# Decoder layer on eight cores: pacing of weight casts, separate buffers for unread search output, and a new plan

### Which function is being tuned?

```python
z = x @ w_in
b_gate, c_gate, u, q, k, v, qi, ki, wi, gates = split(z)
y_a = b_gate * causal_depthwise_conv(c_gate * u, conv_w)
ki = layer_norm(ki)
# indexer: for each query block of 128
score = einsum(wi, relu(qi . ki)) * idx_scale, causal
sel = top_k(score, 256)                    # 256 keys per query
y_b = softmax attention over the selected keys (8 heads, 2 kv heads, dim 64)
proj = einsum(stack(y_a, y_b), w_branch)
mix = sum_branch(sigmoid(gates) * proj) @ w_o
h = layer_norm(ALPHA * x + mix)
x = layer_norm(ALPHA * h + square(relu(h @ w_up)) @ w_down)
```

### Which lines change?

Four things. The bisection steps write their unread elementwise output as bytes into buffers of their own (`spill`, one for each engine). VectorE's lies over `dturn`, so its steps and the transposes into `dturn` wait for each other; ScalarE's shares its place with a later gate buffer, whose load waits for the last ScalarE step. The wait for the transposing DMA moves from the first search step of a tile to its mask. The 30 casts are held back by another list of events: the 4 of `w_o` by steps of tile 3's search, the 10 of `w_down` by steps of tiles 4 to 6 or 7, and the 16 of `w_up` by steps of tiles 6 to 13 (12 casts), by the indexer of pair 7 (3) and by tile 15's first step (1); before, `w_down` went by one step for each tile and `w_up` by the convolution's matmuls. The load of `w_p` waits for the last two mask DMAs, and the first three `w_dn` loads for merge matmuls as well. With these and altered cost figures the plan is drawn anew, with new `LEAD` and `NUDGE` tables, so the order of the work on all engines differs.

```diff
+PRE_AFTER = [("pool", ("bis", 3, it)) for it in (0, 2, 4, 6)] + [("pool", ("bis", i, it)) for i in (4, 5) for it in (1, 4, 7)]
+PRE_AFTER += [("pool", ("bis", 2 * p + t, it)) for p in range(3, 7) for it, t in ((1, 0), (4, 1), (6, 0), (8, 1))]
+PRE_AFTER += [("pe", ("ixb", 7, kc, 3)) for kc in range(3)] + [("pool", ("bis", 15, 0))]
 def pre_after(n):
-    if n < 4:
-        return "pool", ("bis", 3, n)
-    if n < 14:
-        return "pool", ("bis", n, 5)
-    return "pe", ("cc", (n - 14) // 4, (n - 14) % 4)
+    return PRE_AFTER[n]
@@ wdn_after
     if q < 3:
-        return [("ixb", 7, 3, 3)]
+        return [("ixb", 7, 3, 3), ("pp", 0, q)]
@@ parts_of
-        if it == 0 and i >= 4:
-            after.append(("sp", ("mk", i - 2)))
@@
-        part("dve", 0.3 + 0.6 * 0.128 * (u[1] + 1), [("pool", ("bis", u[1], NIT - 1))])
+        part("dve", 0.3 + 0.6 * 0.128 * (u[1] + 1), [("pool", ("bis", u[1], NIT - 1)), ("sp", ("mk", u[1] - 2) if u[1] > 3 else ("mk", -1))])
@@
-        part("sp", 0.6, [("dve", ("mask", i))] + free, lag=2.5, mb=0.033 * (i + 1))
+        part("sp", 0.6, [("dve", ("mask", i))] + free, lag=2.2, mb=0.042 * (i + 1))
@@
-        part("pool", 1.1, all_on("dve", masks_all()), lag=2.0, mb=2.7)
+        part("pool", 1.1, all_on("dve", masks_all()) + all_on("sp", [("mk", 14), ("mk", 15)]), lag=2.0, mb=2.7)
@@
-LEAD = {'bis': -1336, 'cb': -1296, 'cc': -971, ...
+LEAD = {'bis': 2921, 'cb': 789, 'cc': -2308, ...
-NUDGE = {('at', 0, 0): 6040, ('at', 0, 1): 3430, ...
+NUDGE = {('at', 0, 0): 7776, ('at', 0, 1): 5904, ...
@@ declare
+    k.spill = [at(o * KB, "spill%d" % e, [S], BYTE) for e, o in enumerate((164, 182))]
@@ act_program, bis
             if it == 0:
                 act.wait_ge(*dve.at(("tab", i_)))
-                if i_ > 3:
-                    act.wait_ge(*k.mk_in[0].at(("in", i_ - 2)))
-            nc.scalar.activation(out=k.junk[0][:, 0:n], in_=k.score[2 * (p % 2)][:, 0:n], func=AF.Sign, bias=sm[:, 8:9], scale=1.0,
+            nc.scalar.activation(out=k.spill[0][:, 0:n], in_=k.score[2 * (p % 2)][:, 0:n], func=AF.Sign, bias=sm[:, 8:9], scale=1.0,
@@ dve_program, bis
-                if i_ > 3:
-                    v.wait_ge(*k.mk_in[1].at(("in", i_ - 2)))
+            v.wait_ge(*done.at(turned))
+            v.wait_ge(*done.at(counted))
+            counted = ("cnt", i_, it)
-            nc.vector.tensor_scalar(out=k.junk[1][:, 0:n], in0=k.score[2 * (p % 2) + 1][:, 0:n], scalar1=sm[:, 8:9], scalar2=0.0,
+            nc.vector.tensor_scalar(out=k.spill[1][:, 0:n], in0=k.score[2 * (p % 2) + 1][:, 0:n], scalar1=sm[:, 8:9], scalar2=0.0,
@@ dve_program, mask
+            if i_ > 3:
+                v.wait_ge(*k.mk_in[e].at(("in", i_ - 2)))
@@ dve_program, dn
+            v.wait_ge(*done.at(counted))
+            turned = ("rden", m, hp)
@@ pool_program, w_p
+            for i in (14, 15):
+                p.wait_ge(*k.mk_in[i % 2].at(("in", i)))
@@ sp_program, gl, q < 4
                 sp.wait_ge(*pe.at(("ixb", 7, 3, 3)))
+                sp.wait_ge(*act.at(("cnt", 14, NIT - 1)))
```

More of the change, by code:

```diff
@@ L8 @@
 BF16 = mybir.dt.bfloat16
+BYTE = mybir.dt.uint8
 ALU = mybir.AluOpType
@@ L507, in parts_of @@
         elif q < 4:
-            after.append(("pe", ("ixb", 7, 3, 3)))
+            after += [("pe", ("ixb", 7, 3, 3)), ("act", ("bis", 14, NIT - 1))]
         part("sp", 0.55, after, lag=2.0, mb=0.28)
@@ L572 @@
 AFTER_PAIRS = (("attention", (1,)), ("gates", ()), ("convolution", ()))
-LEAD = {'bis': -1336, 'cb': -1296, 'cc': -971, 'const': 311, 'cu': 65, 'cw': -2259, 'dn': -1004, 'down': 1078, 'dw': 1116, 'ga': 878, 'gb': -1115, 'gl': 2324, 'gs': 3830, 'gw': 519, 'hT': 503, 'hr': 981, 'ixa': 330, 'ixb': -301, 'ixe': 1924, 'k': -1034, 'ki': 811, 'kit': 1773, 'kn': 341, 'l2': -731, 'l3': 1033, 'lh': -769, 'ln': 702, 'lq': -4, 'lqi': -6, 'mask': -437, 'mk': 1341, 'nb': -524, 'pp': -1, 'pre': 4376, 'pv': -671, 'q': 403, 'qi': 1182, 'range': -2782, 'rl': 406, 'sc': -108, 'up': -9, 'v': 170, 'warm': 2148, 'wdn': -361, 'wo': -50, 'wup': -1183, 'xr': -890, 'ym': -2000}
+LEAD = {'bis': 2921, 'cb': 789, 'cc': -2308, 'const': 404, 'cu': 2335, 'cw': -2902, 'dn': -1336, 'down': 861, 'dw': 1002, 'ga': 3134, 'gb': 237, 'gl': 4262, 'gs': 2140, 'gw': 2366, 'hT': 535, 'hr': 675, 'ixa': 1540, 'ixb': -810, 'ixe': 5417, 'k': 931, 'ki': 3991, 'kit': 5765, 'kn': 792, 'l2': 2638, 'l3': 722, 'lh': -1043, 'ln': 2565, 'load': 2, 'lq': 2, 'lqi': 589, 'mask': 2755, 'mk': -2535, 'nb': 2362, 'pp': -1372, 'pre': 4816, 'pv': 883, 'q': 769, 'qi': 1722, 'range': 1177, 'rl': 902, 'sc': 1030, 'up': 7, 'v': 2885, 'warm': 5497, 'wdn': 4157, 'wo': -52, 'wup': 436, 'xl': 1, 'xr': -3475, 'ym': -3355}
@@ L574 @@
 SAME_SHAPE = 0
 SWITCH_US = 0.12
-NUDGE = {('at', 0, 0): 6040, ('at', 0, 1): 3430, ('at', 0, 2): 2215, ('at', 0, 3): 1048, ('at', 1, 0): -2928, ('at', 1, 1): -3952, ('at', 1, 2): -2370, ('at', 1, 3): -5003, ('at', 2, 0): 2075, ('at', 2, 1): 5460, ('at', 2, 2): 1170, ('at', 2, 3): 210, ('at', 3, 0): 1061, ('at', 3, 1): 4361, ('at', 3, 2): 347, ('at', 3, 3): -655, ('c', 0): -5584, ('c', 1): 161, ('c', 2): -965, ('c', 3): 64, ('g', 0): 31, ('g', 1): -1597, ('g', 2): -2132, ('g', 3): -2149, ('g', 4): -122, ('g', 5): 11, ('g', 6): -214, ('g', 7): -756, ('ix', 1): 6074, ('ix', 2): 7457, ('ix', 3): 3263, ('ix', 4): -330, ('ix', 5): 3911, ('ix', 6): 2901, ('ix', 7): -189, ('kp', 0): 3147, ('kp', 1): 1438, ('kp', 2): 859, ('kp', 3): 71, ('pp', 0): -1950, ('pp', 1): 167, ('pp', 2): -997, ('pp', 3): 6, ('qp', 0): 1976, ('qp', 1): 215, ('qp', 2): -247, ('qp', 3): -5372, ('vp', 0): 5946, ('vp', 1): -333, ('vp', 2): -36, ('vp', 3): -1655, ('wo', 0): -5, ('wo', 1): 16, ('wo', 2): -21, ('wo', 3): -2}
+NUDGE = {('at', 0, 0): 7776, ('at', 0, 1): 5904, ('at', 0, 2): 3836, ('at', 0, 3): 1725, ('at', 1, 0): -5593, ('at', 1, 1): -7948, ('at', 1, 2): 6541, ('at', 1, 3): 638, ('at', 2, 0): 8102, ('at', 2, 1): 1238, ('at', 2, 2): 3627, ('at', 2, 3): 1476, ('at', 3, 0): -3347, ('at', 3, 1): -314, ('at', 3, 2): -1223, ('at', 3, 3): -4268, ('c', 0): -4325, ('c', 1): 4742, ('c', 2): -4730, ('c', 3): -3467, ('g', 0): 645, ('g', 1): -2091, ('g', 2): -77, ('g', 3): -4507, ('g', 4): -566, ('g', 5): -1544, ('g', 6): -4142, ('g', 7): -1815, ('ix', 1): 8092, ('ix', 2): 6953, ('ix', 3): 5010, ('ix', 4): 639, ('ix', 5): 5533, ('ix', 6): 2577, ('ix', 7): 241, ('kp', 0): 5345, ('kp', 1): 2023, ('kp', 2): -628, ('kp', 3): -2059, ('pp', 0): -5430, ('pp', 1): -700, ('pp', 2): -1181, ('pp', 3): 1846, ('qp', 0): 4973, ('qp', 1): 1386, ('qp', 2): -2260, ('qp', 3): -8416, ('vp', 0): 5054, ('vp', 1): -5669, ('vp', 2): -1281, ('vp', 3): -3497, ('wo', 0): 3018, ('wo', 1): 422, ('wo', 2): -3, ('wo', 3): 15}
@@ L1186, in residual @@
             nc.vector.bn_stats(out=k.st[t % 2][:, half * 6:(half + 1) * 6], in_=r[:, half * 512:(half + 1) * 512]).then_inc(*done.on(("st" + name, t)))
+    turned, counted = ("rden", -1), ("cnt", -1)
     for u in units:
```

### What does the profiler show before the change?

One profiled execution on the slowest core, in us unless ns is written; L12 is line 12 of the kernel. 1 busy time (PEld: TensorE's weight loads), 2 busy tenths in 40 slices (PEclk: granted clock), 3 DMA queues, 4 the chain that ended last, 5 costly groups with the idle time before them and its releaser, 6 DMA issues.

```text
span 1092.5 us, 20492 instructions; the slowest of 8 cores (1083.4 to 1092.5 us)
## 1 busy us (share of the span) xinstructions
PE 1045.8 (96%) x6674; PEld 457.7 (42%) x6674; DVE 676.6 (62%) x1196; ACT 500.2 (46%) x693; POOL 338.2 (31%) x793
## 2 busy tenths in 40 slices
PE   7999999999989889999988999999999999999997
PEld 3445343433334333433333444444444444444443
DVE  1679859886878898889959666544224422442243
ACT  1768868886977864874503553402320132003200
POOL 6375555553421551014437443501001100110011
PEclk9999999999999999999999999999999999999998
DMA  9831466967565559984496855843432243214011
GB/s 140 140 68 26 77 142 157 184 134 164 132 160 91 88 97 159 153 253 159 146 316 195 298 201 174 285 139 116 154 117 78 74 176 136 78 62 170 1 59 39
DMA packets 51943, 151.28 MB, mean 138 GB/s; under 512 B 21664, under 2 KB 21920, under 8 KB 45728
## 3 DMA queue, kind: packets, MB, share of 16 engines
q1 hardware_dynamic: 44544, 114.70, 32.5%
q0 software_dynamic: 7296, 35.28, 21.0%
HBM read 147.32 MB, written 49.28 MB: 180 GB/s over the span
## 4 chain that ended last, share of the span: by engine, by line
PE 80%; issue 6%; DVE 4%; POOL 4%; DMA 3%; ACT 2%; DVEq 0%; POOLq 0%; ACTq 0%; SPq 0%
PE psum L877 41%; PE psum L1039 20%; PE psum L979 5%; PE psum L1013 5%; PE psum L962 3%; PE psum L932 3%; PE psum L950 2%; DMA w_qi<-w_qi 1%; DMA w_o<-w_o_b 1%; DVE ptile L1332 1%; POOL tk L1506 1%; ACT ptile L1105 1%; DMA maskT<-junk 1%; DVE cacc L1380 1%; PE psum L921 1%
## 5 line engine op out<-in xcount | busy, mean ns | idle before, releaser
L877 PE MATMUL psum<-mT,wup 128*128 128x512 bf16 x1024 | 223.8, 379 | 0.4 <-ACT rt L1156 0.4
L1039 PE MATMUL psum<-w_dn,upT 128*128 128x512 bf16 x1024 | 221.7, 379 | 0.0
L1156 ACT ACTIVATE rt<-psum 128x512 bf16<-128x512 f32 x128 | 76.3, 597 | 248.1 <-PE psum L877 243.1
L1105 ACT ACTIVATE ptile<-psum 128x1024 bf16<-128x1024 f32 (+3 forms) x160 | 136.3, 893 | 65.9 <-PE psum L962 65.4
L1039 PEld LDWEIGHTS psum<-w_dn,upT 128*128 128x128 bf16 x1024 | 100.2, 98 | 120.6
L877 PEld LDWEIGHTS psum<-mT,wup 128*128 128x128 bf16 x1024 | 99.8, 98 | 119.5 <-issue 0.6
L1422 DVE TENSOR_TENSOR upT<-rt 128x512 bf16<-128x512 bf16 x128 | 58.6, 462 | 136.3 <-ACT rt L1156 135.9
L1459 POOL TENSOR_SCALAR mv<-mv 128x1 f32<-128x1 f32 (+1 forms) x36 | 15.9, 443 | 382.6 <-DVE mv L1174 382.4
L877 PE MATMUL psum<-xT,w_gs 128*128 128x512 bf16 x512 | 123.2, 387 | 0.5 <-ACT sgs L1131 0.4
L1182 DVE SCALAR_TENSOR_TENSOR xr<-xr,psum 128x512 f32<-128x512 f32 x64 | 43.6, 681 | 124.2 <-PE psum L1039 115.0
L1311 DVE TENSOR_SCALAR_CACHE_REDUCE junk<-score,tk 128x512 bf16<-128x512 f32 (+6 forms) x70 | 107.8, 1540 | 19.0 <-POOL tk L1502 10.3
(11 more groups left out here) (112 smaller groups left out, 1263.2 us busy)
## 6 DMA issues: line engine op xcount, KB each, us to landing
wup<-w_up_b SPq DMA_DIRECT2D x32, 1024.0 KB, 5.0
g_scr<-sgs SPq DMA_DIRECT2D x32, 512.0 KB, 5.5
sgr<-g_scr SPq DMA_DIRECT2D x32, 512.0 KB, 4.6
w_up_b<-w_up POOLq DMA_DIRECT2D x16, 512.0 KB, 7.5
xr<-x SPq DMA_DIRECT2D x16, 512.0 KB, 5.7
h_scr<-nn SPq DMA_DIRECT2D x16, 512.0 KB, 5.6
xr<-h_scr SPq DMA_DIRECT2D x16, 512.0 KB, 3.3
out<-nn SPq DMA_DIRECT2D x32, 256.0 KB, 2.8
```

The lines of the kernel that those rows point to most:

```text
L877: i = nc.tensor.matmul(p, w(c), x[:, c, :], start=(c == 0), stop=(c == n - 1))
L1039: i = nc.tensor.matmul(b.f32, k.upT[f][:, t * 128:(t + 1) * 128], k.w_dn[f // 4][:, f % 4, half * 512:(half + 1) * 512], start=(f == 0), s ...
L1105: nc.scalar.activation(out=k.ptile[:, a % RING, :, 0:n], in_=ps.both(u + (0,), n), func=AF.Exp, scale=0.125).then_inc(*done.on(("exp", m, ...
L1156: nc.scalar.activation(out=k.rt[n % 3], in_=ps.of(u).f32, func=AF.Relu).then_inc(*done.on(u))
```

### How long did it take before?

| | |
|---|---|
| median of 3 runs | 1103.86 us (1099.26 to 1291.08) |
| profiled execution, its own time | 1093.78 us |
| its span, slowest of 8 cores | 1092.5 us (1083.4 to 1092.5) |
| TensorE busy | 1045.8 us, 96% |
| VectorE / ScalarE / GpSimd busy | 62% / 46% / 31% |
| granted TensorE clock, by core | 0.988 to 0.996 |

### Did it help?

The edit cost 3.6% of the run time.

The changed kernel takes 1141.64 us (median of 3 runs), against 1103.86 us before: the ratio is 1.036, with a 95% interval of 1.028 to 1.044. It is slower by about 40 us. The forecast was 1095 us. Each of the two medians includes one run far above the others (1291.08 and 1284.4 us), and the ratio is that of the other runs.

What follows compares the result with a forecast made beforehand. TensorE was taken as the bound, with 46.7 us idle in 1092.5. Gains of 3, 2 and 2 us, some 7 us, less perhaps 1 us of new waits, took about 1101 us to 1095 us, range 1084 to 1107.

Steps and rivals of the forecast that it cites:

- the forecast's own rival: Casts among earlier masks delay transposes, an in-order engine and TensorE behind: 8 us lost, no gain, 1109 us; over 2% slower: 0.03.
- the stretch of the last masks: At 350 to 450 us, without the w_up casts, last masks land sooner: about a third of the idle time back, 3 us.
- searches no longer delayed before 350 us: Before 350 us, the first search step no longer waits for the mask DMA: 2 us won.
- the same bytes are moved, now beside the searches of earlier tiles: The w_up casts move beside earlier tiles' searches with unchanged bytes; no cost was put in the sum for this.
- the new plan may order the merge better: At 550 to 600 us, the turn to the merge: about 2 us of the 7.7 us of TensorE's idle time won.
- That the buffers of their own cost nothing: In the search steps, the byte output and added waits on VectorE's own older operations should cost nothing visible.

### Why was the prediction wrong?

**What bounds the kernel** was read rightly: TensorE, with 46.7 us of idle time in 1092.5. The conclusion was one-sided. Little idle time means that little can be won, but nothing in it limits what can be lost. The range (up to 1107 us) was drawn as if both sides were small, and even the 1109 us of the forecast's own rival lay outside it.

**That the stretch of the last masks would be relieved** came true. In 365 to 460 us TensorE's busy time rose from 87.1 to 93.0 us as the DMA share fell from 0.77 to 0.37. The forecast counted 3 us for it and the stretch gave more, 6 us. The 2 us that it counted for searches no longer delayed before 350 us did not come: the searches ended later, and the last mask was sent 33 us later.

**The step that failed first: "the same bytes are moved, now beside the searches of earlier tiles"**, taken as free of cost. Those stretches had no slack: TensorE was busy for 197.5 of 205 us from 160 to 365 us. There the casts met two users of the DMA engines on which engines that work in order wait, the gate stores and the mask transposes. A gate store took 18.5 us and one 20.9 us, the median going from 5.5 to 8.2 us. ScalarE stood 18.5 us (9.5 to 20.4 over the eight cores) at sigmoids whose four buffers were not yet stored, with the indexer's relus behind them and TensorE behind those, and the granted clock of the stretch went from 0.99 to 0.92. With 22 of the 30 casts left out the stores had a median of 3.6 us, ScalarE's wait for them was gone on every core, and the changed kernel was at 1.021 instead of 1.036 of the time before: some 17 us of the 40. In the old order with the old pacing the same 22 casts cost nothing (ratio 1.000); in the old order with the new pacing the kernel took 1143.8 us, a ratio of 1.045, and ScalarE waited 10.2 us for gate stores there too. Bytes that are free in one place are dear in another.

The measured ratios to the kernel before, with the order of work in the rows and the casts in the columns (the pacing is the list of events that hold the casts back):

| | all casts, old pacing | all casts, new pacing | 8 of 30 casts |
|---|---|---|---|
| old order | 1.000 | 1.045 | 1.000 |
| new order, with all else of the change | 1.033 | 1.036 | 1.021 |

The two parts do not add up to one split. The new pacing costs 48 us in the old order and hardly anything in the new one, which was drawn for it; the new order costs some 36 us with the old pacing, 23 with few casts, and nothing over the old order with the new pacing. The 17 and 23 us hold for one way of taking the change apart, with few casts in both orders. Either part alone, put on the kernel before, made it slower by over 3%.

The Trainium skill, page "DMA: Bandwidth & Descriptors", section "Issuing engines are not separate DMA queues", says that DMAs started by ScalarE, SyncE or GpSimd run on the same 16 DMA engines and interleave, whoever started them. By that, stores issued by SyncE and casts issued by GpSimd share these engines; the traces agree, with the store's median at 3.6 us without most casts and 8.2 us with them.

**The step that failed second: "the new plan may order the merge better"**, with 2 us won there, and nothing charged for the new order ahead of it. The new order and the rest of the change, with only 8 casts made in both kernels, cost about 23 us (1.021 against 1.000). Up to 160 us TensorE is busy for 135.3 us instead of 145.9 in the old order with 8 casts, with many small waits on ScalarE and VectorE, none over 1.5 us between 95 and 155 us, and at a granted clock of 0.94 instead of 0.97. From 160 to 365 us it is busy for 196.3 us instead of 199.6, at 0.95 instead of 1.00. And when the last mask is sent, more of the attention is left to do: 424 of its 640 matmuls that read the probabilities, instead of 352 in the kernel before. The matmuls, before and in the changed kernel with 8 casts, up to the last mask and after it:

```profile
0.00:411.00 411.00, 31.43 (x288) 0.98 0.62 120
411.00:660.00 249.00, 39.87 (x352) 0.99 0.76 208
```

```profile
0.00:421.50 421.50, 25.70 (x216) 0.95 0.51 97
421.50:680.00 258.50, 49.27 (x424) 0.97 0.64 186
```

The work that had filled TensorE beside the searches was spent differently: more convolution matmuls are done by then (264 of 384 instead of 232), and less attention.

**The main cause in one account.** The kernel became some 40 us slower because the change delays the last mask by 33 us, and because its order of work then takes 11 to 13 us longer from that mask to the end. Of the 33 us some 23 go with the casts that now lie beside the gates and searches, and 10 with the new order and the rest of the change. The time from the last mask's transpose to the last matmul that reads `w_up` hardly depends on what went before (the slowest core, and the range of the eight cores):

| kernel | last mask sent, us | last w_up matmul, us | between | between, 8 cores |
|---|---|---|---|---|
| before | 411.1 | 1029.2 | 618.1 | 615.3 to 620.5 |
| before, 8 casts | 411.3 | 1031.5 | 620.2 | 616.8 to 620.9 |
| before, new pacing | 458.9 | 1078.8 | 619.9 | 617.0 to 620.5 |
| changed, old tables | 501.6 | 1120.8 | 619.2 | 616.6 to 622.0 |
| changed, 8 casts | 421.5 | 1054.9 | 633.4 | 630.5 to 633.6 |
| changed, old first loads | 438.2 | 1072.2 | 634.0 | 629.0 to 634.0 |
| changed, old pacing | 427.1 | 1066.2 | 639.1 | 632.2 to 639.1 |
| changed | 444.4 | 1073.9 | 629.5 | 628.2 to 633.8 |

So the changed kernel ends 44.7 us later by this mark: 33.3 us because the searches and their masks end later, and 11.4 us because its order takes longer from there. With 8 casts in both orders the two parts are 10.2 and 13.2 us, together 23.4: that is the order's, with the rest of the change in it. The 22 casts make 19.0 us in the new order, 22.9 ahead of the last mask less 3.9 after it. The ratios say nearly the same, 23 and 17 us. With the casts put back to the old events in the new order the masks recover 17.3 us on the slowest core (12 at the median of the eight), but 9.6 us (5) go after them. The casts of `w_up` are then issued from 352 to 471 us, and VectorE waits 8.1 us once for a gate load, with TensorE behind it; that this wait is the whole of the loss was not shown. The measured ratio came down only from 1.036 to 1.033, and the two intervals overlap.

The longer time after the mask goes with the new priority tables. In the changed kernel with the two old tables, everything else of the change in place, it was 619.2 us, close to the 618.1 us of the kernel before. So the later waits of `w_p` and `w_down` and the buffers do not lengthen that part by themselves, though in this run more of the other work may have been done by then, as its last mask came 57 us later still.

**That the buffers of their own cost nothing** in the operation itself is borne out by the trace (1541 ns a step on VectorE against 1540, 1255 against 1255 on ScalarE). What they bring was small from the start, 3.5 us of VectorE's and ScalarE's waits. No run had this part alone, nor the later waits of `w_p` and `w_down`, so their share of the delay ahead of the last mask, in the 23 us called the order's, is open.

**The rival of the forecast** had the right mechanism, a late DMA with an engine in order behind it and TensorE behind that, but priced it as one stretch with 8 us. It struck twice by way of the gate stores, which the rival did not name, and moved the point from which the whole second half of the kernel starts.

**A late start was not the cause.** The new plan starts the first matmul on loaded data at 20.5 us instead of 14.5, since it issues the small load it needs ninth instead of fifth. With the old order of the first loads the last mask was 6.2 us earlier on the slowest core and 1.0 us at the median of the eight, and the kernel took 1138.7 us, the same ratio of 1.036 as the change.

### What carries over to other kernels?

When background transfers are moved, look at the stretch that receives them: its slack on the bound engine, and which engines that work in order wait there on a DMA. A busy share of 96% limits what a new plan can win, not what it can lose; price a replan by a milestone that everything later hangs on (here the last mask) and by the work that is still left at it. Priorities drawn for one set of waits and estimates need not suit another: in this kernel the old ones, with the new waits and pacing, gave 1174.3 us.

### What did the runs show of the hardware?

A mask transpose can hold its issuing queue far longer than its median of 1.5 us: in the changed kernel 9.42 us once and 14.96 us once with casts beside it, and at most 2.5 us with 8 casts only. The kernel before has one of 9.49 us too, at 397 us, with two casts of `w_up` issued within 4 us of it, and at most 3.7 us with 8 casts. Casts beside a transpose are not enough for it: with the new pacing in the old order none took over 4.4 us on the slowest core. What else it takes is open. An idle spell is paid twice: in the two stalls of the changed kernel, 200 to 240 and 300 to 325 us, TensorE was idle for 17.6 us of 65, and the granted clock was 0.87, so part of the work there ran at the lower of its two levels, 1.2 GHz instead of 2.4; the kernel before had 1.00 at 200 to 250 and at 300 to 350 us. Over the whole kernel this is a good part of the loss. The changed kernel with the old order of first loads is as slow as the changed one, and its trace has all 6674 matmuls: against the kernel before, TensorE was idle for 27.1 us more (73.8 instead of 46.7), and busy for 16.6 us more with the same matmuls (1062.4 instead of 1045.8), at a mean granted clock of 0.970 instead of 0.988.
